# A hybrid decoder step on one core: the Mixer in four single-tile groups, decode attention in slots of its own

## The chip, the cores and the metric

The kernel runs on one core of a Trainium2 chip. The metric is the device time of one execution in microseconds (us), and the figure for a kernel is the median of its timed runs. The profile is one further execution, recorded by the hardware profiler. A core has TensorE (PE; PEld is its weight load), VectorE (DVE), ScalarE (ACT), GpSimd (POOL) and SyncE (SP). Transfers run on 16 DMA engines, whichever engine issues them.

## What is computed

One layer for 512 prompt tokens (four tiles of 128) and 32 sample tokens (8 sequences of 4, called PT in the code). The Mixer is a parallel pair of branches: stick-breaking attention and retention. Sample tokens attend over 4096 past positions in a paged cache. A PEER expert block follows: eight heads pick 16 of 16384 experts for every token, and each picked expert is one row of `peer_u` and one of `peer_v` (1024 floats each). At the end a gate adds a per-layer embedding.

```
def mixer_inputs(x, pos, norm_g, w_in, q_g, k_g):
    h = rms_norm(x, norm_g)
    proj = h @ w_in
    ...
def peer_block(h, w_q, sub_keys, u_tab, v_tab):
    q = (h @ w_q).reshape(T, PEER_HEADS, 2, PEER_HALF)
    s = jnp.einsum('thcd,hcnd->thcn', q.astype(F32), sub_keys.astype(F32))
    ...
    u = u_tab[e]
    act = jax.nn.gelu(jnp.einsum('thkd,td->thk', u, h).astype(F32))
    return jnp.einsum('thk,thkd->td', (g * act).astype(h.dtype), v_tab[e])
def merge_and_channel(...):
    y_a = o_a ... @ w_a_up
    y_b = ob ... @ w_b_up
    merged = jax.nn.sigmoid(ga_pre) * y_a + jax.nn.sigmoid(gb_pre) * y_b
    x = x + merged @ w_out
    x = x + peer_apply(rms_norm(x, norm_ffn_g), ...)
    gate = jax.nn.sigmoid(rms_norm(x, norm_ple_g) @ w_ple_gate)
    return x + gate * (p_emb @ w_ple)
```

## The kernel before

The work has two strands. The **expert strand** has 34 slots: one for each of the eight heads of a prompt tile (4 x 8), and two for the sample, whose 32 rows fill 128 partitions with four heads at once. A slot gathers 16 blocks of 128 rows of `peer_u` and 16 of `peer_v` into a ring of 16 buffers (`gather`, L2009, issued by POOL; 512 KB each). For a U block VectorE takes the dot products with the token's row (`dve_dots`, L1917); only then may a V block overwrite that buffer. PE multiplies the V blocks with their weights (`pe_weigh`, L1998, four steps a slot), and only after a step may the next slot's U blocks overwrite its four buffers. VectorE finds the top 16 of a head two slots ahead (`dve_topk`).

The **Mixer strand** has groups of tiles: group 0 has tile 0, group 1 has tile 1 and the sample, group 2 has tiles 2 and 3. A group passes through the stages N (norm), Q (attention inputs), A (prompt attention), D (decode attention, group 1 alone), R (retention inputs), T (retention), G (gate), M (merge), O (output and second norm) and K (expert queries and scores). Group 0 runs before the first slot. It uses the gather ring's memory as its own, and POOL waits for its K stage. The others run between the steps of the expert strand: each stage is a generator on each engine that yields a due time, counted in slots, and the engine's program places all steps that are due ahead of the next expert step (`Background.until`, `when`, `stage_times`). `GROUP_SLOT` gives group 1 the slots -0.5 to 5.9 and group 2 the slots 6.02 to 15.9. All engines' steps of one unit have the same due time, so in each queue a step that waits for another engine stands at the same place as the step that it waits for, and everything behind it in that queue waits too.

Weights come from SyncE in blocks of 512 x 512 floats (`load_weights`, L439) into three buffers, 44 blocks for a group, each used by all the tiles of a group (`project`, L453; `pe_queries`, L1031). The pages of the cache also come from SyncE, one load for each page with its number read from a table (`page`, L2030; `load_pages`, L2035); two units of keys and two of values are held, and a unit is four pages of each. PE turns keys (L749), multiplies them with the queries and weighs values (L812). The last stage of all is the gate, one for each tile and one for the sample, in slots 18 to 34 (`pe_gating`).

Of the kernel before, what the change touches and what calls it, by code (L numbers as in the profile page):

```python
# [7 lines left out]
F32 = mybir.dt.float32  # L8
# [6 lines left out]
P = 128  # L15
# [90 lines left out]
class Group:  # L106


    def __init__(self, no, tiles, sample, earlier, heads):
        self.no, self.tiles, self.sample = no, tiles, sample  # L110
        self.items = tiles + [PT] * sample
        self.n = len(self.items)
        self.n0 = earlier
        self.nt = len(tiles)
        self.width = P * self.nt + NS * sample
        self.heads = heads
        self.steps = H // heads
# [5 lines left out]
    def order(self, blocks):  # L123

        out = []
        for c in range(blocks):
            for t in self.tiles:
                out.append((c, t))
            if self.sample and c:
                out.append((c - 1, PT))  # L130
        if self.sample:
            out.append((blocks - 1, PT))
        return out

    def begin(self, j):
        return P * max(0, j - self.tiles[0])

    def reach(self, j):
        return self.nt * P - self.begin(j)
# [5 lines left out]
GROUP_OF = {t: g.no for g in GROUPS for t in g.items}  # L145
# [13 lines left out]
END = F_AT + 10328  # L159
SB_AT = END - 10 * 256  # L160


def memory_of(q):

    f = F_AT
    if q == 1:
        b = KV_AT + 2048
        return dict(hT=f, QT=f + 1280, QTs=f + 1792, KTs=f + 1920, Vs=f + 2048,
                    X0=f + 2560, JUNK0=f + 5632,
                    SQ=f + 2560, QG=f + 3584, QK=f + 4608, PARTS1=f + 6144,  # L170
                    Z=f + 2560, E=f + 6656, oaT=f + 9296,
                    QBT=b, KBT=b + 640, SD=b + 1280, QS=b + 1536, KD=b + 1792,
                    KB=f + 2560, VB=f + 3584, RC=f + 5632, RS=f + 6656, QR=f + 7680, PARTS4=f + 8704,
                    JUNK5=f + 8704, SB=f + 5632, QM=f + 7680, KM=f + 1280, QSs=f + 2304, SDs=f + 2432,
                    OBT=b, GATE=f + 5632, PARTS6=f + 6656,
                    SG=f + 2560, M=f + 3584, MTMP=f + 7680, PARTS7=f + 8704,
                    MT=b, X=f + 5632, H2=f + 3584, GAIN=f + 7680, SQ8=f + 2560, hT2=b, PARTS8=f + 8704,
                    KEYS=f, KEYT=f + 2560, QP=f + 4608)
    b = KV_AT if q else RING_AT
    out = dict(hT=f, X0=f + 2048, JUNK0=f + 4096,  # L180
               QT=f + 2048, SQ=f + 3072, QG=f + 4096, QK=f + 5120,
               oaT=f + 3072, Z=f + 4096, E=f + 5888,
               QBT=b, KBT=b + 1024, KB=b + 2048, QR=b + 3072, VB=f + 4096, RC=f + 2048, RS=f + 6144,
               SD=f + 2048, QS=f + 2304, KD=f + 2560, JUNK5=f + 6144,
               OBT=b, GATE=f + 6144, SG=f + 2048, M=f + 4096, MTMP=f + 6144,
               MT=b, X=b + 2048, H2=f + 4096, GAIN=f + 2048, SQ8=f + 6144, hT2=b,
               KEYS=f, KEYT=f + 2048, QP=f + 6144)
    if q == 0:
        out.update(Z=RING_AT + 8192, E=RING_AT + 9216)
    return out  # L190
# [13 lines left out]
def stage_times():  # L204
# [9 lines left out]
    for t in GATE_ORDER:  # L214
        lo, hi = GATE_SLOT[t]
        out[t, "L"] = (lo, (hi - lo) / 6)
# [2077 lines left out]
```

## Time and profile before

| | us |
|---|---|
| median of three timed runs | 2877.15 |
| the runs | 2869.53 to 2877.79 |
| profiled run | 2866.99 |
| its span, first to last instruction | 2865.0 |
| busy PE / DVE / POOL / ACT | 1831.4 / 1312.3 / 1227.7 / 493.1 |

The transfers of that run are 896 MB at a mean of 313 GB/s. A share of the DMA engines is the mean over all 16; it reads up to 1.03 here. A busy PE is not one at its peak, since matmuls are pipelined. A wait is put down to what came last by the profile.

### The profile page before, as it was taken

To read this page: it belongs to the slowest core of one execution; us is meant where nothing else is said; L and a number is where in the kernel's file an instruction comes from. 1 tells how busy PE (TensorE), PEld (TensorE's weight loads), DVE (VectorE), ACT (ScalarE), POOL (GpSimd) and SP (SyncE) were. 2 spreads that over 40 slices of the span, in tenths; PEclk is the share of its full clock that TensorE was granted. 3 is DMA by queue.
4 is the path that set the end of the run, shared out by engine and by line. 5 is a ranking of instruction groups with operands and counts; after the bars stand their busy time and mean duration, and the time that the engine had idled before them with its cause. 6 is when DMAs were issued, how large, how long until landed. Compare 5 with 4: busy or idle time off the path is not lost.

```text
span 2865.0 us, 32111 instructions
## 1 busy us (share of the span) xinstructions
PE 1831.4 (64%) x10812; PEld 932.5 (33%) x10812; DVE 1312.3 (46%) x3316; ACT 493.1 (17%) x1044; POOL 1227.7 (43%) x1172
## 2 busy tenths in 40 slices
PE   5985567676667688876756879887626553235334
PEld 2454244444444243235334333335401110001001
DVE  1113432222222344242557655455557767667753
ACT  2111234333333012011122021011001110001001
POOL 0003431021012142222645655457487767777772
PEclk8997788788888678888978989999857766567666
DMA  5777688899799876777876989899999999999994
GB/s 180 263 248 226 255 295 290 260 315 339 241 310 348 292 274 250 293 248 254 284 280 233 362 300 361 338 343 352 365 364 402 409 373 394 357 410 410 409 408 176
DMA packets 328694, 896.09 MB, mean 313 GB/s; under 512 B 34194, under 2 KB 43571, under 8 KB 328403
## 3 DMA queue, kind: packets, MB, share of 16 engines
q0 software_dynamic: 160512, 580.99, 54.1%
q1 hardware_dynamic: 165762, 307.14, 31.5%
q10 hardware_dynamic: 2256, 5.90, 0.5%
q8 instruction: 88, 1.44, 0.2%
q14 instruction: 76, 0.61, 0.1%
HBM read 878.70 MB, written 15.20 MB: 312 GB/s over the span
## 4 chain that ended last, share of the span: by engine, by line
PE 25%; POOL 17%; DMA 16%; SPq 12%; issue 10%; DVE 6%; ACT 2%; DVEq 0%; ACTq 0%; POOLq 0%
POOL arena L2009 17%; PE ps L453 10%; SPq L2030 6%; SPq L2035 6%; PE ps L1998 4%; DMA arena<-in_w_in_dram 3%; PE ps L1031 3%; DMA arena<-in_cache_k_dram 3%; DMA arena<-in_peer_w_q_dram 2%; DMA arena<-in_peer_v_dram,arena 2%; DMA arena<-in_peer_u_dram,arena 2%; DVE arena L1917 2%; DMA arena<-in_w_b_up_dram 2%; PE ps L749 1%; PE ps L706 1%
## 5 line engine op out<-in xcount | busy, mean ns | idle before, releaser
L2009 POOL DMA_INDIRECT arena<-in_peer_u_dram,arena x544 | 577.7, 1062 | 900.1 <-PE ps L1998 734.6
L2009 POOL DMA_INDIRECT arena<-in_peer_v_dram,arena x544 | 608.3, 1118 | 446.4 <-DVE arena L1917 280.8
L1917 DVE CUSTOM_DVE_ANT_0 arena<-arena 128x1024 f32<-128x1024 f32 x544 | 654.2, 1222 | 284.5 <-DMA arena<-in_peer_u_dram,arena 270.7
L1998 PE MATMUL ps<-arena 128*32 128x512 f32 x2176 | 353.3, 785 | 486.4 <-DMA arena<-in_peer_v_dram,arena 390.7
L453 PE MATMUL ps<-arena 128*128 128x512 f32 x1152 | 551.6, 634 | 92.0 <-DMA arena<-in_w_in_dram 42.7
L453 PEld LDWEIGHTS ps<-arena 128*128 128x128 f32 x1152 | 227.1, 203 | 403.7 <-issue 294.7
L1998 PEld LDWEIGHTS ps<-arena 128*32 128x32 f32 x2176 | 75.9, 131 | 715.9 <-issue 614.1
L749 PE MATMUL ps<-arena 128*128 128x128 f32 x1024 | 187.6, 345 | 140.9 <-DMA arena<-in_cache_k_dram 124.4
L749 PEld LDWEIGHTS ps<-arena 128*128 128x128 f32 x1024 | 146.8, 175 | 203.6 <-DMA arena<-in_cache_k_dram 158.0
L1211 ACT ACTIVATE arena<-ps 128x512 f32<-128x512 f32 x256 | 145.4, 596 | 297.1 <-PE ps L749 296.7
L1031 PE MATMUL ps<-arena 128*128 128x128 f32 (+2 forms) x768 | 143.5, 343 | 49.4 <-DMA arena<-in_peer_w_q_dram 49.4
L2006 POOL DMA_DIRECT2D arena<-h_for_experts x80 | 41.5, 534 | 244.5 <-DVE arena L348 244.5
L1031 PEld LDWEIGHTS ps<-arena 128*128 128x128 f32 x768 | 123.1, 207 | 65.5 <-DMA arena<-in_peer_w_q_dram 51.9
L812 PE MATMUL ps<-arena 128*32 128x512 f32 x512 | 83.8, 731 | 55.4 <-DMA arena<-in_cache_v_dram 55.4
L760 PE MATMUL ps<-arena 128*32 128x128 f32 x2048 | 84.6, 317 | 0.2 <-ACT arena L1211 0.2
L640 PE MATMUL ps<-arena 128*128 128x128 f32 (+1 forms) x280 | 46.2, 313 | 51.7 <-DVE arena L1466 30.9
L1809 DVE COPY arena<-ps 128x128 f32<-128x128 f32 x64 | 17.0, 288 | 130.7 <-PE ps L1012 130.7
L1074 PE MATMUL ps<-arena 128*128 128x512 f32 (+1 forms) x160 | 72.2, 605 | 0.0
L760 PEld LDWEIGHTS ps<-arena 128*32 128x32 f32 x2048 | 63.5, 128 | 18.0 <-ACT arena L1211 10.1
L698 PE MATMUL ps<-arena 64*128 64x128 f32 (+1 forms) x112 | 29.8, 447 | 57.9 <-DVE arena L1515 51.2
L640 PEld LDWEIGHTS ps<-arena 128*128 128x128 f32 (+1 forms) x280 | 37.1, 168 | 77.6 <-issue 44.2
L1590 DVE COPY arena<-ps 128x1 f32<-128x1 f32 x16 | 2.5, 159 | 129.3 <-PE ps L786 129.3
(219 smaller groups left out, 1747.7 us busy)
## 6 DMA issues: line engine op xcount, KB each, us to landing
arena<-in_w_in_dram SPq DMA_DIRECT2D x78, 1024.0 KB, 7.4
arena<-in_cache_k_dram SPq DMA_DIRECT2D x256, 256.0 KB
arena<-in_cache_v_dram SPq DMA_DIRECT2D x256, 256.0 KB, 3.6
arena<-in_peer_w_q_dram SPq DMA_DIRECT2D x24, 1024.0 KB, 8.6
arena<-in_w_b_up_dram SPq DMA_DIRECT2D x12, 1024.0 KB, 10.1
arena<-in_w_out_dram SPq DMA_DIRECT2D x12, 1024.0 KB, 7.1
arena<-h_for_experts POOLq DMA_DIRECT2D x80, 128.0 KB, 9.5
arena<-in_peer_u_dram,arena POOLq DMA_INDIRECT x544, 9.8
```

Of the source, the lines that this page charges most:

```text
L453: last = pe.matmul(bank[0:rows(t), :], x[:, c, g.at(t)], weight(pe, g.no, name, c), start=(c == 0), stop=(c == nd - 1))
L640: last = pe.transpose(bank[:, k * P:k * P + n], src[0:n, k * P:(k + 1) * P], ident[0:n, 0:n])
L749: last = pe.transpose(ps[:, hp % 2, k * P:(k + 1) * P], KP[i % 2][:, k, hp * P:(hp + 1) * P], ident)
L760: last = pe.matmul(ps[32 * k:32 * k + 32, 2, r * P:(r + 1) * P], Qb[:, p // 2 % 2, hp, :], KPT[:, r % 2, hp, k * P:(k + 1) * P], start=(hp ...
L812: last = pe.matmul(ps[32 * k:32 * k + 32, 3, :], AdT[:, r, 32 * k:32 * k + 32], VP[i % 2][:, k, :], start=(m == 0 and r == 0 and k > 0), s ...
L1031: last = pe.matmul(bank[:, 0:g.width], w[:, (nb % 4) * P:(nb % 4 + 1) * P], a["hT2"][:, c, :], start=(c == 0), stop=(c == DC - 1))
L1211: act.activation(KPT[:, i % 2, hp, :], ps[:, hp % 2, :], ACT.Copy).then_inc(keys_kept, 1)
L1917: dve.tensor_tensor_reduce(ring[j], ring[j], HREP[:, g, :], 1.0, 0.0, ALU.mult, ALU.add, A16[:, p, 4 * g + a:4 * g + a + 1]).then_inc(u_us ...
L1998: last = pe.matmul(ps[32 * g:32 * g + 32, V_SUM + n, :], DG[:, p, 4 * g + a, :], ring[4 * a + g][:, n * 512:(n + 1) * 512], start=(first_o ...
L2009: pool.indirect_dma_start(ring[j], None, table, bass.IndirectOffsetOnAxis(ap=IDX[:, i % 2, 4 * g + a:4 * g + a + 1], axis=0)).then_inc(row ...
L2030: return sp.value_load(table[0:1, at:at + 1], min_val=0, max_val=ins["cache_k"].shape[1] - 1)
L2035: sp.dma_start(dst[:, k, :], pages[bass.ds(page(u // 4, u % 4, k), 1)].rearrange("a p d -> p (a d)")).then_inc(landed, 16)
```

## The change

- Four groups of one prompt tile each (0, 1, 2, and 3 with the sample), and a fifth without a tile that finishes the sample after its decode attention: `au`, `wo` and `wq` products, norm and expert scores. The sample's gated retention product and its sigmoids are stored to memory in group 3 and read back in group 4.
- Decode attention becomes a stage of group 4, due in slots 22.02 to 28.9, with the sample's merge, output and queries in 28.95 to 29.95. Groups 1, 2 and 3 are due in -0.5 to 5.95, 6.02 to 13.95 and 14.02 to 21.95.
- The sample's two expert slots move from 16 and 17 to the end (32, 33). The five gates move to slots 30.1 to 33.9.
- Steps of one unit get due times of their own on each engine: PE first, ACT and DVE half a unit or more later, and the steps that use their results a unit after that. Several steps move from DVE to ACT: evacuation of the turned merge and second norm, and of the scores.
- Group 0 no longer uses the ring's memory; top-k, softmax and index of slots 0 and 1 lie inside its K stage. POOL waits for the first stored h rows in place of the end of K.
- Values and the decode work areas use the weight buffers' memory, so weights of group 4 are loaded after D.
- Weights: a group's blocks are loaded for one tile instead of up to two. The norm's gain is loaded at the group's start.

```
-GROUPS = [Group(0, [0], 0, 0, 4), Group(1, [1], 1, 1, 4), Group(2, [2, 3], 0, 3, 1)]
-BLOCKS = [(0, range(0, 8)), (1, range(8, 16)), (PT, range(16, 18)), (2, range(18, 26)), (3, range(26, 34))]
+for items_, late_, heads_ in (([0], [0], 4), ([1], [1], 4), ([2], [2], 2), ([3, PT], [3], 2), ([], [PT], 2)):
+    GROUPS.append(Group(len(GROUPS), items_, late_, heads_, list(GROUPS)))
+BLOCKS = [(0, range(0, 8)), (1, range(8, 16)), (2, range(16, 24)), (3, range(24, 32)), (PT, range(32, 34))]
...
-    b = KV_AT if q else RING_AT
...
+STAGE_UNITS = {"N": (3.0, lambda g: g.n + 1), "Q": (8.0, lambda g: len(g.order(3)) + 4), "A": (6.0, lambda g: g.steps + 4),
+               "R": (8.0, lambda g: len(g.order(4)) + 4), "T": (2.5, lambda g: RH + 12 * g.sample + 3),
+               "G": (8.0, lambda g: len(g.order(2)) + 4), "M": (6.0, lambda g: 8 + 6 * g.sample + 3 if g.n else 5),
+               "O": (6.0, lambda g: 7), "K": (3.5, lambda g: 2 * PEER_H + 3), "D": (5.5, lambda g: 80)}
...
-GATE_ORDER = [0, 1, PT, 2, 3]
-GATE_SLOT = {0: (18.02, 20.0), 1: (20.1, 22.0), PT: (22.1, 24.0), 2: (27.1, 30.0), 3: (33.7, 33.9)}
-GROUP_SLOT = {0: (-2.0, -1.0), 1: (-0.5, 5.9), 2: (6.02, 15.9)}
+GATE_ORDER = [0, 1, 2, 3, PT]
+GATE_SLOT = {0: (30.1, 31.0), 1: (31.0, 32.0), 2: (32.0, 32.9), 3: (32.9, 33.5), PT: (33.7, 33.9)}
+PARTS_OF_TIME = [([(0, s) for s in "NQARTGMOK"], -2.0, -1.0), ([(1, s) for s in "NQARTGMOK"], -0.5, 5.95),
+                 ([(2, s) for s in "NQARTGMOK"], 6.02, 13.95), ([(3, s) for s in "NQARTGMOK"], 14.02, 21.95),
+                 ([(4, "D")], 22.02, 28.9), ([(4, s) for s in "MOK"], 28.95, 29.95)]
...
-        VP = [mem(KV_AT + 6144 + 2048 * k, 4, 512) for k in range(2)]
+        VP = [mem(W_AT + 2048 * k, 4, 512) for k in range(2)]
...
         def act_merge(act, g):
...
+                if c % 2 == 0 and g.n:
+                    yield when(q, "M", begins(pr, n) + 0.9)
...
         def dve_merge(dve, g):
...
+            if not g.n:
+                dve.wait_ge(ms_in, 32)
+            for n, c, t in products(g):
+                yield when(q, "M", begins(pr, n) + 1.3)
...
         def act_queries(act, g):
...
+            def keep_scores(nb):
+                bank = wait_full(act, s_use[nb])
+                freed(act.activation(score_area(t)[:, nb // 2, nb % 2, :], bank[:, 0:P], ACT.Copy), s_use[nb])
...
             @block.sync
...
                     load_weights(sp, q, "gb1", 0)
-                    if q == 2:
+                    if g.sample:
                         sp.wait_ge(t_state, RH * PT)
                         sp.dma_start(outs["ret_prompt"][0, 0].rearrange("h d e -> d h e"), ST).then_inc(ret_stored, 16)
+                        states()
...
+                    load_weights(sp, q, "bu0", 0)
+                    drained(q, "G", "pe", "act", "dve")
+                    load_late_x(g)
+                    load_weights(sp, q, "wo0")
                     if g.sample:
...
+                        sp.wait_ge(m_product, product_no(g, 3, PT))
+                        sp.dma_start(md[0], a["M"][0:NS, 1, :]).then_inc(ms_stored, 16)
...
+                sp.wait_ge(table_in, 16)
+                load_cache()
+                g = GROUPS[4]
+                drained(4, "D", "pe", "act", "dve")
+                sp.dma_start(AREA[4]["M"][0:NS, 0, :], md[0]).then_inc(ms_in, 16)
+                sp.dma_start(AREA[4]["SGA"][0:NS, :], md[1]).then_inc(ms_in, 16)
+                load_weights(sp, 4, "au1", 0)
...
             @block.gpsimd
             def _(pool):
-                for who in ("pe", "act", "dve"):
-                    past(pool, who, 0, "K")
-                pool.wait_ge(xd_stored, 16 * GROUPS[0].n)
-                pool.wait_ge(h2_stored, 16 * GROUPS[0].n)
-                load_h_rows(pool, 0, 0)
+                pool.wait_ge(h2_stored, 16)
+                for g in range(4):
+                    load_h_rows(pool, 0, g)
...
             @block.vector
...
                 mixer = Background(dve_mixer(dve))
+                mixer.until(when(0, "K", 5))
+                dve_topk(dve, 0)
+                mixer.until(when(0, "K", 8))
+                dve_topk(dve, 1)
                 mixer.until(-0.9)
-                dve_topk(dve, 0)
-                dve_topk(dve, 1)
-                mixer.until(-0.3)
                 dve_dots(dve, 0, lambda j: None)
```

## Rows read from the trace of the kernel before

**Rows 1.** The page: DMA busy tenths and GB/s in 40 equal slices.
```profile
DMA  5777688899799876777876989899999999999994
GB/s 180 263 248 226 255 295 290 260 315 339 241 310 348 292 274 250 293 248 254 284 280 233 362 300 361 338 343 352 365 364 402 409 373 394 357 410 410 409 408 176
```
**Rows 2.** Windows, all engines; the first line names the columns.
```profile
core 0: us, PE busy (x) PEld busy (x) DVE busy (x) ACT busy (x) POOL busy (x), PEclk, DMA share, GB/s
0.00:254.00 254.00, 194.23 (x750) 111.55 (x750) 44.84 (x124) 40.41 (x89) 2.38 (x8) 0.91 0.65 216
254.00:361.00 107.00, 58.93 (x264) 27.43 (x257) 51.59 (x133) 22.86 (x43) 53.91 (x45) 0.71 0.78 272
361.00:973.00 612.00, 413.03 (x4166) 265.60 (x4162) 164.76 (x426) 205.43 (x404) 99.21 (x96) 0.79 0.88 296
973.00:1350.00 377.00, 300.41 (x1391) 148.33 (x1391) 136.10 (x323) 50.18 (x118) 112.39 (x96) 0.84 0.75 271
1350.00:1785.00 435.00, 317.25 (x1373) 160.78 (x1374) 251.23 (x658) 79.22 (x155) 234.73 (x208) 0.87 0.84 303
1785.00:1989.00 204.00, 165.61 (x686) 80.08 (x685) 110.64 (x277) 24.34 (x49) 113.81 (x112) 0.92 0.94 348
1989.00:2055.00 66.00, 49.91 (x276) 39.02 (x276) 25.53 (x59) 4.18 (x13) 31.01 (x31) 0.87 0.97 347
2055.00:2120.00 65.00, 17.30 (x134) 4.41 (x133) 42.73 (x129) 1.49 (x8) 47.96 (x50) 0.62 1.02 367
2120.00:2653.00 533.00, 232.02 (x1340) 70.70 (x1340) 372.65 (x939) 54.37 (x134) 405.35 (x401) 0.67 1.02 392
2653.00:2818.00 165.00, 51.00 (x352) 12.35 (x352) 108.02 (x248) 2.75 (x16) 126.00 (x128) 0.61 1.03 408
2818.00:2865.00 47.00, 31.77 (x102) 12.29 (x98) 4.21 (x7) 7.83 (x16) 0.94 (x1) 0.75 0.14 56
```
**Rows 3.** Instructions of L749 and L812: duration ns min/median/max, first and last start.
```profile
L749 PE MATMUL ps<-arena x1024: 272/327/477, 365.5 to 922.1; 128*128 128x128 f32 x171
...
L812 PE MATMUL ps<-arena x512: 589/617/1062, 434.7 to 969.5; 128*32 128x512 f32 x171
```
**Rows 4.** Timeline of SP in decode: start us, us, instruction.
```profile
604.45 3.64 SPq L2035 DMA_DIRECT2D arena<-in_cache_k_dram  x4
608.85 3.63 SPq L2035 DMA_DIRECT2D arena<-in_cache_v_dram  x4
```
**Rows 5.** Waits of SP's queue, 361 to 973: us in total, times, longest.
```profile
SPq L2030 <- PE ps L749: 67.8, 13, 39.2
```
**Rows 6.** Waits of all engines, 361 to 973.
```profile
DVE arena L1559 <- PE ps L770: 129.7, 8, 25.9
DVE arena L1590 <- PE ps L786: 129.3, 16, 14.6
```
**Rows 7.** DMA issues: count, KB each, median us to landing.
```profile
arena<-in_w_in_dram SPq DMA_DIRECT2D x78, 1024.0 KB, 7.4
arena<-in_cache_k_dram SPq DMA_DIRECT2D x256, 256.0 KB
...
arena<-in_w_ple_gate_dram SPq DMA_DIRECT2D x2, 2048.0 KB, 23.8
```
**Rows 8.** DMA queue of the gathers: packets, MB, share of 16 engines.
```profile
q0 software_dynamic: 160512, 580.99, 54.1%
```
**Rows 9.** Instructions of L1031 in the ramp, 190 to 250.
```profile
L1031 PE MATMUL ps<-arena x256: 275/275/422, 197.2 to 242.8; 128*128 128x128 f32 x128
```
**Rows 10.** Timeline of POOL: its first h rows, first U and first V gather.
```profile
244.94 2.18 POOL L2006 DMA_DIRECT2D arena<-h_for_experts  x4 [244.48 <-DVE arena L348]
254.69 0.99 POOL L2009 DMA_INDIRECT arena<-in_peer_u_dram,arena  x1 [7.57 <-ACT arena L1974]
...
307.48 17.73 POOL L2009 DMA_INDIRECT arena<-in_peer_v_dram,arena  x1 [26.17 <-DVE arena L1917]
```
**Rows 11.** Instructions of L1031 in group 1, 1234 to 1373.
```profile
L1031 PE MATMUL ps<-arena x256: 299/299/637, 1279.8 to 1347.9; 128*128 128x160 f32 x128
```

More of the change, by code:

```diff
@@ L106, with __init__ @@
 class Group:
[L109 to L115, printed above, removed]
+    def __init__(self, no, items, late, heads, earlier):
+        self.no, self.items, self.late = no, items, late
+        self.tile = items[0] if items else None
+        self.sample = PT in items
+        self.n = len(items)
+        self.n0 = sum(e.n for e in earlier)
+        self.l0 = sum(len(e.late) for e in earlier)
+        self.width = sum(rows(t) for t in items)
         self.heads = heads
-        self.steps = H // heads
+        self.steps = H // heads if items else 0
+        self.h0 = sum(e.steps for e in earlier)
+        self.keys = range(self.tile + 1) if items else range(0)
+        self.zw = heads * P * len(self.keys)
     def at(self, t):
@@ L724, in outputs @@
[L724 to L737 removed]
+                    lo, at = 64 * (hd % 2), k // 2 * P
@@ new lines, in outputs @@
+                    for j in g.keys:
+                        w = (j * hb + k) * P
+                        last = pe.matmul(bank[lo:lo + 64, at:at + P], V[j][:, hd * HD:(hd + 1) * HD], a["Z"][:, h % 2, w:w + P],
+                                         start=(j == 0), stop=(j == g.tile))
+                filled(last, out[h])
+            for x in range(g.steps + 3):
+                yield when(q, "A", x)
+                if x == 0:
+                    wait_free(pe, *plan[q, "Q"][1], *plan[q, "Q"][0].use.values())
+                if x < g.steps:
+                    scores(x)
+                yield when(q, "A", x + 0.4)
+                if 0 <= x - 2 < g.steps:
+                    outputs(x - 2)
+                if 0 <= x - 1 < g.steps:
+                    suffixes(x - 1)
@@ L891, in pe_retention @@
[L891 to L900 removed]
+            sc, ob, st, own = plan[q, "T"]
@@ L971, in pe_output @@
+            if -1 in pr.parts_at:
+                yield when(q, "M", 0)
+                pe_parts(pe, g, pr, 0, source, slice(0, NS))
+            for n in range(len(pr.order)):
+                yield when(q, "M", begins(pr, n))
+                if g.n and n == 1:
+                    wait_free(pe, *plan[q, "G"][1])
+                pe_product(pe, g, pr, n, source, a.get("PARTS7"), cs=None if g.n else slice(0, NS))
         def pe_output(pe, g):
-            q, a = g.no, AREA[g.no]
-            turned, order, use, part, after, turned2 = plan[q, "O"]
+            q, a, t = g.no, AREA[g.no], g.late[0]
```

1556 lines of the change are left out of this document (782 added, 774 removed).

## The prediction

> **What bounds the kernel now.** I read the slices of the page first [rows 1]: the transfer engines are at 5 to 8 tenths while the Mixer runs beside the expert slots and at 9 from the middle on, while the bytes per second climb from 180 to 400. So there are two regimes, and the windows [rows 2] put numbers on them. In the last four slots (2653 to 2818 us, POOL x128 is four times the 32 gathers of a slot) nothing but gathers runs: 165 / 4 = 41 us a slot at DMA share 1.03. That stretch is bound by transfers. Before 1989 us the share is under 1. The idle time of the transfer engines there is length times (1 - share): 107 x 0.22 + 612 x 0.12 + 377 x 0.25 + 435 x 0.16 + 204 x 0.06 = 273 us. From 1989 to 2818 it is nil. The ramp before the first gather takes 254 us, the tail 47 us. So 2865 = 254 ramp + 2291 busy + 273 idle + 47 tail. PE is busy 81% at the most (204 us stretch), so it is no bound over long stretches.
>
> Why do transfers idle? In the decode stretch (361 to 973, [rows 3] for its first and last products) the schedule has put 78 decode units into about three slots: POOL x96 is three slots' gathers in 612 us [rows 2]. SyncE issues the pages without a break: 4 pages each 4.41 us, start to start [rows 4], so the 512 pages [rows 7] take 128 x 4.41 = 564 us of the 612, and it stood waiting for the keys' turns only 68 us [rows 5]. VectorE meanwhile stood 130 us each for two small products of PE [rows 6], and it is VectorE whose dot products let the next gathers go. The three slots' gathers are over long before the slot is.
>
> **The change, part by part.** I make the sum as transfer time plus idle time, against the profiled run (span 2865.0, run 2867.0; the median of the three timed runs, 2877.2, lies 0.35% above it, and about 0.3% is what a measurement of this kernel can tell from no change).
>
> Bytes added. Each group loads 44 weight blocks of 1024 KB [rows 7], 46.1 MB. Three groups become four, and the sample's own last steps (au, wo, wq) load 14 blocks again, 14.7 MB. The sub-keys (1 MB) are loaded five times, not three, and with gains, two stores and two loads of the sample's merge this is some 64 MB. Nothing is removed against it.
>
> Rates at full share, GB/s divided by share [rows 2]: 271/0.75 = 361, 303/0.84 = 361, 348/0.94 = 370, 347/0.97 = 358, 367/1.02 = 360. I take 362 where weights and gathers mix. The decode stretch gives 296/0.88 = 336 with few gathers; with nearly half the bytes gathers, I take 345 of the bounds 336 and 362. Gathers alone: 392/1.02 = 384 to 408/1.03 = 396. In the last slots the engines moved 408 GB/s [rows 2]. The Trainium skill (DMA: Bandwidth & Descriptors, section Bandwidth) says that between HBM and SBUF the HBM side binds at about 358 GB/s for a core; the trace disagrees, and by the page the last four slots of the list below would take 218 us, not 199, and the sum 20 us more.
>
> A slot's gathers are 581 MB [rows 8], less 10.5 MB of h rows, over 34 slots: 16.8 MB. Transfer time after the ramp:
> - tile 1, 6 slots: 100.7 + 46.1 + some 7 small = 154 MB, at 362: 425 us
> - tile 2, 8 slots: 134.2 + 53 = 187 MB: 517 us
> - tile 3 and the sample, 8 slots: 187 + 8.4 of states = 196 MB: 541 us
> - decode, 7 slots: 117.4 + 134.2 of pages = 252 MB, at 345: 730 us
> - slot 29 with merge, output and queries of the sample: 16.8 + 14.7 + 4 = 35.5 MB: 98 us
> - slots 30 to 33 with the gates: 67.1 + 11 = 78 MB, at 392: 199 us
> Sum 2510 us, 219 more than now: 64 MB at 362 is 177, the rest is that slots 18 to 29 lose their undisturbed gathers.
>
> Ramp. Group 0 no longer lies in the gather ring, and the first top-k sits inside its queries' stage. That stage now begins at 197 us and ends at 243 [rows 9]; h rows and first gather follow it at 245 and 255, the first V gather at 307 because VectorE starts group 1 first [rows 10]. With indices put after about 11 of 19 units, the gather starts near 228: a gain of 26, between 0 (if ACT's added score copies hold the stage up) and 50. Tail: 32 rows instead of 128 in the last gate, but one more sum: 45 for 47, bounds 40 and 60.
>
> Idle time. This is what the change is to win. What is late next, and where:
> - Each group begins with a chain of load, square, root, scale, turn on all engines while their queues hold the expert steps behind it: PE's waiting weigh steps hold the U gathers, VectorE's dot products the V gathers. 973 to 1350, which ends in such a boundary, has 94 us idle [rows 2]. I put 15 on each of three boundaries, 45 (bounds 10 and 110).
> - Inside the tile groups each slot has half the steps it has now, and consumers come half a unit later. The two best mixed stretches have 3% and 6% idle; 3% of 1483 is 45 (bounds 0 and 120). PE covers it: the whole Mixer of one tile is 194 us busy in the ramp, with 8 slots' weighing at 51/4 = 13 us it is 57% of 517.
> - Decode: SyncE's 564 us now lies beside 730 us of transfers, so transfers last longest. Only two units of pages are loaded ahead, so a wait of PE for V rows stops SyncE: 4%, 30 (bounds 0 and 95).
> - Slot 29. The weight buffers hold values during decode, so the first block is issued after it, and merge, output, norm and queries are one chain. Queries alone took 46 us in the ramp and 68 beside gathers [rows 9, 11]; six earlier blocks at 7.4 us to landing [rows 7] with their products make 55 more: 101 to 140 us, say 125, so 27 idle past the 98 of transfers.
> - Five gates in 3.9 slots behind a weight load of 23.8 us [rows 7] that now starts only when the last queries are through: 18 (bounds 0 and 60).
> Sum 165 against 273.
>
> Total: 228 + 2510 + 45 + 165 = 2948 span, 2950 as a run. ACT takes over the score and turn copies of VectorE; it is busy a third of decode and less elsewhere, so they cost nothing; were that cover gone, the tile groups' 120 is the bound. The added waits stand in SyncE's queue. In group 3 the states' stores now come ahead of bu0, and the sample's products ahead of wo1, so a late product there holds back a weight block that PE needs next; the wait on table_in holds the first pages. I take them inside the idle terms of the boundaries and tile groups. POOL waits for the same stores per tile, earlier than it needs them, at no cost.
>
> **Rivals.**
> 1. The half unit of distance closes nearly all gaps, as 1989 to 2055 already runs at share 0.97 [rows 2]: idle 60 in all, 2785 + 60 = 2845. It decides once idle falls under 2867 - 2785 = 82 us. Against it: boundaries, slot 29 and gates are serial, and they alone are 90. The Trainium skill (Perfetto Trace Analysis, section Identifying Performance Opportunities) says that regimes with different most-contended engines may gain from interleaving. Read so, moving decode under gathers would give this rival's time; but transfers lead both regimes here, 0.88 and 1.02, so the trace gives it little room.
> 2. Decode and the end turn serial: PE waits longer for V rows, SyncE stops with it, and 564 us grow by some 36 a slot to 816, 56 over my 760; slot 29 and the gates add 40. 3045.
> 3. The due times only sort each queue and the waits stay: idle keeps the share of 1350 to 1989, (70 + 12) / 639 = 13%, so 2311 x 0.13 / 0.87 = 345. 3150.
>
> **How the numbers follow.** Forecast 0.52, rival 1 0.24, rival 2 0.15, rival 3 0.09. The time is the forecast's, 2950. The rates' bounds (355 to 375 for the mix) move it by 40 to 70, the idle terms' bounds by about 100. The range 2820 to 3080 takes in those, rival 2 and most of rival 1, and leaves out the best third of rival 1 and nearly all of rival 3. Faster holds most of rival 1 and a little of the forecast's lower edge: 0.22; same, 0.07; slower, 0.71.
>
> **What would show it.** Right: read bytes near 960 MB in all for 896; DMA share above 0.93 in the tile groups and decode, at 355 to 370 GB/s; first gather near 228; decode stretch near 760 us; slots 30 to 33 near 50 each. Wrong: rates at full share above 380 in the mix, idle under 82, or decode far from 760 in either direction, with SyncE issuing without a break (rival 2's bound) rather than waiting.

## The result and the profile after

The changed kernel takes 2982.1 us (median of 4 runs, 2979.1 to 2987.4) against 2873.3 us of the kernel before on the same chip (4 runs, 2857.9 to 2877.8): ratio 1.039, interval 1.035 to 1.044. It is slower. Its profiled run took 2979.1 us with a span of 2977.0; before, 2867.0 and 2865.0 (the span grew by 112 us).

First the page of the changed kernel: busy tenths of the transfer engines and GB/s in 40 equal slices, then the bytes (before: 896.09 MB). They answer to [rows 1].

```profile
DMA  5879999997999999697969998989989898995892
GB/s 195 271 247 352 331 375 402 350 346 286 333 373 405 380 395 389 244 351 257 399 218 348 355 380 311 319 289 322 359 309 342 300 345 311 335 377 217 302 380 102
DMA packets 360763, 960.27 MB, mean 323 GB/s; under 512 B 35249, under 2 KB 44626, under 8 KB 360466
```

The 9s now begin in the fourth slice, where before they stood together only from slice 27 on, and the nine slices before the last at 357 to 410 GB/s, in which hardly anything but gathers ran, are gone. The load is level, and there is more of it: 64 MB.

Windows of the changed kernel, by stage, with the columns of [rows 2] (stretch, length, busy time of PE, PEld, DVE, ACT and POOL, clock of PE, DMA share, GB/s). In order: ramp, tile 1, tile 2, tile 3 with the sample in three pieces, decode, the sample's last steps, the last gathers with the gates, tail.

```profile
0.00:229.00 229.00, 182.61 (x646) 99.59 (x647) 45.36 (x136) 43.27 (x99) 8.39 (x21) 0.92 0.72 234
229.00:687.00 458.00, 292.31 (x1477) 150.58 (x1475) 233.59 (x577) 58.39 (x152) 255.34 (x223) 0.82 0.96 364
687.00:1199.00 512.00, 315.17 (x1604) 156.81 (x1604) 277.43 (x702) 67.30 (x164) 291.75 (x270) 0.78 0.97 365
1199.00:1440.00 241.00, 150.59 (x807) 72.28 (x806) 129.24 (x318) 42.14 (x81) 119.99 (x113) 0.79 0.81 293
1440.00:1543.00 103.00, 59.03 (x268) 31.74 (x265) 49.12 (x120) 9.10 (x34) 41.60 (x36) 0.58 0.83 304
1543.00:1824.00 281.00, 195.42 (x1045) 97.38 (x1043) 133.65 (x338) 42.03 (x100) 145.60 (x128) 0.84 0.92 354
1824.00:2589.00 765.00, 481.16 (x4552) 287.92 (x4552) 263.89 (x688) 204.78 (x420) 223.31 (x218) 0.74 0.90 318
2589.00:2742.00 153.00, 99.46 (x480) 64.98 (x480) 48.06 (x113) 13.62 (x43) 60.44 (x55) 0.56 0.81 300
2742.00:2915.00 173.00, 99.54 (x425) 38.04 (x426) 90.86 (x216) 35.23 (x78) 108.60 (x112) 0.77 0.94 345
2915.00:2977.00 62.00, 45.52 (x150) 13.62 (x148) 8.25 (x14) 9.50 (x19) 0.00 (x0) 0.87 0.11 40
```

Counted as the prediction counts, length times (1 - share), the transfers idle for 18 + 15 + 46 + 17 + 22 + 76 + 29 + 10 = 233 us between ramp and tail, against 273 before. (The shares are read to 0.01, so each of these totals is good to some 10 us.) The busy time is 2977 - 229 - 62 - 233 = 2453, against 2291. So the 112 us are: ramp -25, busy transfers +162, idle -40, tail +15.

Decode, which answers to [rows 3] and [rows 5]: first and last start of the score transposes (L772) and value products (L843) of the changed kernel, then what SP waited for from 1824 to 2589 (us in total, times, longest).

```profile
L772 PE MATMUL ps<-arena x1024: 272/325/478, 1832.9 to 2528.8; 128*128 128x128 f32 x171
L843 PE MATMUL ps<-arena x512: 592/868/1063, 1931.2 to 2581.3; 128*32 128x512 f32 x171
SPq L2098 <- PE ps L772: 155.5, 36, 10.0
SPq L2098 <- PE ps L843: 21.6, 9, 8.7
```

From the first transpose to the last value product are now 748 us; before they were 604. SP waits for free page buffers 177 us, where it waited 68 for the transposes before: it no longer sets the pace alone (e11 and e12 below).

### The profile page after: what moved, and what is told of

Its sections match the earlier page's. It is cut to its first block, busy times and chain, and to the rows that moved or that the text cites. A ratio compares the mean times of both kernels' runs of the same rounds, so it can differ in the third digit from the quotient of the medians.

```text
span 2977.0 us, 33590 instructions
## 1 busy us (share of the span) xinstructions
PE 1920.8 (65%) x11444; PEld 1012.9 (34%) x11444; DVE 1279.5 (43%) x3220; ACT 525.4 (18%) x1184; POOL 1255.0 (42%) x1172
## 2 busy tenths in 40 slices
DMA packets 360763, 960.27 MB, mean 323 GB/s; under 512 B 35249, under 2 KB 44626, under 8 KB 360466
## 3 DMA queue, kind: packets, MB, share of 16 engines
q0 software_dynamic: 160512, 580.99, 51.8%
## 4 chain that ended last, share of the span: by engine, by line
DMA 26%; PE 25%; SPq 7%; issue 4%; DVE 4%; POOL 4%; ACT 2%; DVEq 0%; ACTq 0%; POOLq 0%
DMA arena<-in_cache_v_dram 6%; PE ps L451 5%; DMA arena<-in_w_in_dram 4%; POOL arena L2061 4%; PE ps L2050 4%; SPq L2098 4%; PE ps L1040 3%; DMA arena<-in_cache_k_dram 3%; DMA arena<-in_peer_w_q_dram 3%; SPq L2103 3%; DMA arena<-in_peer_u_dram,arena 3%; PE ps L772 2%; PE ps L1085 2%; PE ps L843 2%; DMA arena<-in_w_out_dram 1%
## 5 line engine op out<-in xcount | busy, mean ns | idle before, releaser
L2061 POOL DMA_INDIRECT arena<-in_peer_u_dram,arena x544 | 592.2, 1089 | 1125.1 <-PE ps L2050 949.8
L2061 POOL DMA_INDIRECT arena<-in_peer_v_dram,arena x544 | 622.1, 1144 | 341.8 <-DVE arena L1971 183.5
L451 PE MATMUL ps<-arena 128*128 128x512 f32 x1152 | 578.0, 658 | 130.7 <-DMA arena<-in_w_in_dram 67.7
L2050 PE MATMUL ps<-arena 128*32 128x512 f32 x2176 | 324.4, 725 | 134.3 <-DMA arena<-in_peer_v_dram,arena 98.8
L451 PEld LDWEIGHTS ps<-arena 128*128 128x128 f32 x1152 | 235.3, 211 | 462.9 <-issue 337.3
L772 PE MATMUL ps<-arena 128*128 128x128 f32 x1024 | 188.1, 344 | 173.8 <-DMA arena<-in_cache_k_dram 144.8
L1040 PE MATMUL ps<-arena 128*128 128x128 f32 (+1 forms) x1280 | 204.0, 321 | 108.7 <-DMA arena<-in_peer_w_q_dram 108.7
L772 PEld LDWEIGHTS ps<-arena 128*128 128x128 f32 x1024 | 149.4, 177 | 259.2 <-DMA arena<-in_cache_k_dram 155.6
L1040 PEld LDWEIGHTS ps<-arena 128*128 128x128 f32 x1280 | 192.2, 236 | 128.1 <-DMA arena<-in_peer_w_q_dram 111.4
L2050 PEld LDWEIGHTS ps<-arena 128*32 128x32 f32 x2176 | 70.6, 126 | 310.5 <-issue 270.6
L843 PE MATMUL ps<-arena 128*32 128x512 f32 x512 | 96.1, 832 | 107.6 <-DMA arena<-in_cache_v_dram 106.9
L666 PE MATMUL ps<-arena 128*128 128x128 f32 (+1 forms) x280 | 47.8, 319 | 150.2 <-DVE arena L1525 88.0
L1989 DVE TENSOR_SCALAR arena<-arena 128x16 f32<-128x16 f32 x34 | 6.6, 194 | 224.9 <-ACT arena L2037 224.9
L783 PE MATMUL ps<-arena 128*32 128x128 f32 x2048 | 94.9, 344 | 1.9 <-ACT arena L1229 1.9
L461 PE MATMUL ps<-arena 128*32 128x512 f32 x288 | 47.8, 664 | 32.0 <-DMA arena<-in_w_a_up_dram 17.9
L1461 ACT ACTIVATE arena<-ps 128x128 f32<-128x128 f32 (+1 forms) x80 | 20.7, 261 | 269.8 <-PE ps L1040 269.7
```

Source lines behind the costliest of these rows:

```text
L451: last = pe.matmul(bank[0:rows(t), :], x[:, c, cs], weight(pe, g.no, name, c), start=(c == 0), stop=(c == nd - 1))
L772: last = pe.transpose(ps[:, hp % 2, k * P:(k + 1) * P], KP[i % 2][:, k, hp * P:(hp + 1) * P], ident)
L783: last = pe.matmul(ps[32 * k:32 * k + 32, 2, r * P:(r + 1) * P], Qb[:, p // 2 % 2, hp, :], KPT[:, r % 2, hp, k * P:(k + 1) * P], start=(hp ...
L843: last = pe.matmul(ps[32 * k:32 * k + 32, 3, :], AdT[:, r, 32 * k:32 * k + 32], VP[i % 2][:, k, :], start=(m == 0 and r == 0 and k > 0), s ...
L1040: last = pe.matmul(bank[:, 0:n], w[:, (nb % 4) * P:(nb % 4 + 1) * P], a["hT2"][:, c, :], start=(c == 0), stop=(c == DC - 1))
L2050: last = pe.matmul(ps[32 * g:32 * g + 32, V_SUM + n, :], DG[:, p, 4 * g + a, :], ring[4 * a + g][:, n * 512:(n + 1) * 512], start=(first_o ...
```

## The experiments

Each is compared with runs of the kernel before on the same chip (medians 2871 to 2877 us), and stage by stage in its profile. The time of the changed kernel is 2982 throughout; since the medians of the kernel before differ by up to 6 us from chip to chip, a difference of that size between it and a run below says nothing. The theory was the prediction's account: in the changed kernel transfers bind the tile groups and decode, so the added bytes cost their transfer time; in the kernel before, SP's page issues pace decode. The rival: the order of the steps sets the time and transfers fill it.

### e1: half of the weight bytes, over half of the partitions

```
-sp.dma_start(wbuf[k % W_BUFS], weight_source(...))
+upper = P // 2 if W_HALVES[k][0] in (1, 2, 3) else P
+sp.dma_start(wbuf[k % W_BUFS][0:upper], weight_source(...)[0:upper])
```

> The changed kernel, but the weight blocks of groups 1 to 3 load 64 of their 128 partitions (the rest keeps what group 0 left there): about 69 MB fewer, near the 64 MB that the change added, with the same instructions. What is left out is half of the weights of 24 of 33 tiles. Theory (the tile groups stand at a busy share of 0.96 and 0.97, so a byte there costs its full transfer time): 69 MB at about 370 GB/s = 185 us off, 2800 us, groups 1 and 2 about 50 to 65 us shorter each. Rival (the half-unit offsets and the lockstep of mixer and turns set the time, transfers only fill it): under 60 us off, 2920 us or more, and the busy share in groups 1 and 2 falls to about 0.85 at nearly unchanged lengths.

Measured: 2972.0 us, ratio 1.035 (1.032 to 1.039): 10 us for 69 MB, so the theory's 185 failed. Yet the rival's sign, a falling share, is absent too. Windows of tile 1 and tile 2 in e1:

```profile
229.00:678.00 449.00, 284.13 (x1442) 143.97 (x1442) 233.08 (x577) 58.08 (x151) 236.59 (x220) 0.81 0.98 318
678.00:1183.00 505.00, 303.71 (x1599) 150.98 (x1600) 276.45 (x702) 66.66 (x161) 279.17 (x268) 0.80 0.98 323
```

The transfer engines are as busy as ever, at 318 GB/s in place of 364. The queues tell why a byte became dearer. Queue, packets, MB, share of 16 engines: first the changed kernel, then e1.

```profile
q0 software_dynamic: 160512, 580.99, 51.8%
q1 hardware_dynamic: 197826, 371.24, 35.5%
...
q0 software_dynamic: 160512, 580.99, 55.8%
q1 hardware_dynamic: 164034, 302.04, 32.1%
```

The same 160512 gather packets took 7.5% longer (0.558 x 2971.7 against 0.518 x 2977), and the hardware queue lost 19% of its bytes but 10% of its time. The half of the partitions that is still written explains the sum. As an estimate, take all 44 blocks of group 1 to fall in tile 1's stretch and all other bytes to spread evenly. In the changed kernel each half takes 364 x 458 / 2 = 83 MB in tile 1, 182 GB/s. In e1 the lower half takes 23 MB of cut weights (44 blocks of 0.52 MB) and half of the remaining 120, again 83 MB, in 449 us: 185 GB/s. Cutting the upper half's bytes left the loaded half as it was. So e1 did not test what it was made for, and e5 repeats it over all partitions.

### e2: steps back on whole units

```
-return lo + one * unit
+return lo + one * (unit if stage == "L" else math.floor(unit))
```

> The changed kernel with the steps put back on whole units in every stage but the memory layers (the group's stages otherwise where they were). Theory (the half-unit spacing is what closed the gaps between producer and consumer, idle 3 to 4% in the tile groups): idle in groups 1 and 2 goes to 8 to 13% as before, 40 to 80 us longer, 3020 to 3060 us. Rival (the spacing of half a unit changes nothing, the gaps closed because four groups bring more transfers per slot): within 15 us of the changed kernel.

Measured: 2975.5 us, ratio 1.035 (1.032 to 1.038), by the rival. Windows of e2: tile 1, tile 2, tile 3 with the sample, decode.

```profile
229.00:696.00 467.00, 298.53 (x1506) 154.16 (x1494) 233.76 (x582) 59.54 (x157) 249.78 (x224) 0.80 0.95 359
696.00:1209.00 513.00, 321.79 (x1603) 156.99 (x1603) 277.14 (x702) 67.51 (x163) 299.52 (x268) 0.77 0.96 364
1209.00:1834.00 625.00, 405.45 (x2116) 200.63 (x2116) 311.48 (x775) 95.44 (x214) 311.75 (x276) 0.78 0.87 322
1834.00:2588.00 754.00, 468.39 (x4522) 275.74 (x4524) 262.39 (x686) 205.60 (x420) 232.31 (x218) 0.76 0.92 322
```

Shares and lengths are those of the changed kernel (0.96, 0.97, 0.86 over 625 us, 0.90) within 2 points and 11 us. The half-unit distance is worth nothing here, neither gain nor loss. Distances of a whole unit stay in e2, so it tests the half unit and not every distance.

### e3 and e4: half-partition pages in the changed kernel and in the kernel before

```
-sp.dma_start(dst[:, k, :], <page>)
+sp.dma_start(dst[0:P if u < 2 else P // 2, k, :], <page>[0:P if u < 2 else P // 2])
```

> The changed kernel, but cache pages from the third unit on load 64 of 128 partitions: about 63 MB fewer in the decode stage, with the same instructions. What is left out is half of every such page. Theory (decode is transfer-bound: busy share 0.90): 63 MB at about 353 GB/s = 178 us off, D from 765 to about 590, total about 2805 us. Rival (decode goes in lockstep with the turns and SP's page issues, whose four pages need 4.41 us): D shrinks by less than 60 us, total 2920 us or more.

> The kernel before with the same edit (64 of 128 partitions of the pages from the third unit on, half of every such page left out). Theory (there SP's issue of the pages bounds decode, 128 groups of four at 4.41 us = 564 of the 612 us): D stays within 30 us of 612, total at least 2835 us. Rival (decode before is bound by transfers or by their landing time): D falls by 100 us or more, total under 2770 us.

Measured: e3 2988.0 us (decode 778, no change in the time); e4 2929.4 us, ratio 1.019 (1.014 to 1.023), 55 us longer with 65 MB less to read. e3 suffers from what e1 showed and says little about decode. e4 says more. SP in decode of e4 (start, length, instructions), then the extents:

```profile
600.08 4.18 SPq L2035 DMA_DIRECT2D arena<-in_cache_v_dram  x4
...
635.72 4.57 SPq L2035 DMA_DIRECT2D arena<-in_cache_k_dram  x4
...
L749 PE MATMUL ps<-arena x1024: 272/417/478, 367.1 to 968.1; 128*128 128x128 f32 x171
L812 PE MATMUL ps<-arena x512: 589/617/1063, 434.4 to 1019.4; 128*32 128x512 f32 x171
```

The two rows are seven groups of four pages apart: 35.64 / 7 = 5.09 us a group. [rows 4] show 4.41 for one group; over twelve from 600.03 to 653.88 us the kernel before took 4.49. At 5.09 the 128 groups take 652 us, at 4.49 575. The extent grew with it, from 604 to 652 us, while the DMA share of decode (366 to 1023) fell to 0.64. Time follows the issue and not the bytes. The expected "within 30 us" was missed because the issue itself became slower. That half of the partitions fills more slowly (e1) is not excluded by e4; e6, over all partitions, settles that.

### e5: half of the weight and page bytes, over all partitions, in the changed kernel

```
+some = 2 if W_HALVES[k][0] in (1, 2, 3) else 4
+sp.dma_start(wbuf[k % W_BUFS][:, 0:some, :], weight_source(...)[:, 0:some, :])
+sp.dma_start(dst[:, k, 0:512 if u < 2 else 256], <page>[:, 0:512 if u < 2 else 256])
```

> The changed kernel with fewer bytes over all 128 partitions: weight blocks of groups 1 to 3 load two of their four row chunks (69 MB fewer) and cache pages from the third unit on load half of their columns (63 MB fewer); half of these weights and pages is left out. Theory (transfers bound the tile groups and decode; halving the partitions saved nothing because the half that is still written carries the same bytes as before): groups 1 and 2 are 55 to 65 us shorter each, decode from 765 to about 590, total 2620 to 2700 us. Rival (pace set by the order of the steps, whatever the bytes): each stage within 15 us, total above 2900 us.

Measured: 2742.8 us, ratio 0.954 (0.951 to 0.957). Windows of e5: tile 1, tile 2, tile 3 with the sample, decode.

```profile
230.00:626.00 396.00, 280.46 (x1478) 146.00 (x1476) 233.74 (x577) 58.52 (x152) 253.32 (x221) 0.83 0.95 361
626.00:1080.00 454.00, 302.33 (x1606) 151.77 (x1606) 277.26 (x702) 67.12 (x163) 291.27 (x269) 0.82 0.96 361
1080.00:1650.00 570.00, 397.99 (x2112) 197.46 (x2112) 310.65 (x775) 93.00 (x212) 316.18 (x279) 0.79 0.85 311
1650.00:2352.00 702.00, 457.25 (x4556) 274.11 (x4555) 262.96 (x683) 204.47 (x422) 228.15 (x219) 0.78 0.75 257
```

The tile groups are 62, 58 and 55 us shorter, 175 in all, with unchanged shares: 69 MB at 376 GB/s (365 / 0.97, tile 2 of the changed kernel) would be 184. There the theory holds: a byte costs its transfer time. In decode it holds by a third: 65 MB less give 63 us, not 178, and the share falls to 0.75, so just behind the transfers, near 700 us, stands another limit. The total lies 43 us above the range that the theory gave, all of it from decode.

### e6: the same two cuts in the kernel before

The diff is that of e5, with groups 1 and 2.

> The kernel before with the same two cuts over all 128 partitions (weights of groups 1 and 2, 46 MB fewer; pages, 63 MB fewer). Theory (decode of before is paced by SP's page issues: four pages 4.41 us start to start with whole pages, about 5.0 us with pages over 64 partitions, and decode grew by as much as that): with the same number of issues the extent of the score transposes and value products stays at 605 us within 20, and only the weights give time, 40 to 120 us, total 2750 to 2830 us. Rival (decode before was bound by transfers or by one half of the partitions): that extent falls by 100 us or more, total under 2680 us.

Measured: 2766.9 us, ratio 0.963 (0.960 to 0.966). Decode of e6 and the two stretches behind it by window, then extents (L750 and L813 are its transposes and value products):

```profile
357.00:948.00 591.00, 402.33 (x4136) 259.94 (x4136) 161.19 (x409) 204.69 (x401) 96.67 (x93) 0.80 0.61 196
948.00:1292.00 344.00, 291.00 (x1388) 143.44 (x1388) 134.90 (x322) 50.27 (x118) 114.14 (x96) 0.86 0.68 239
1292.00:1952.00 660.00, 522.85 (x2342) 276.80 (x2340) 389.82 (x997) 107.82 (x217) 384.00 (x351) 0.90 0.85 307
...
L750 PE MATMUL ps<-arena x1024: 272/326/476, 357.2 to 898.6; 128*128 128x128 f32 x171
L813 PE MATMUL ps<-arena x512: 589/617/1062, 421.6 to 944.2; 128*32 128x512 f32 x171
```

587 us for 604, with the share down from 0.88 to 0.61: decode of the kernel before does not hang on its bytes. SP issued four such pages every 4.55 us (601.00 to 655.64, twelve groups), nearly as whole ones. The 46 MB of weights give most of the 104 us: 33 and 46 in the two stretches behind decode (377 and 706 us before) and 5 in the first slot, about 1.8 us a MB.

### e7: the changed start alone, on the kernel before

```
-b = KV_AT if q else RING_AT       # group 0 leaves the gather ring
+if q == 0: return dict(hT=f, QT=f + 1280, ...)
-mixer.until(-0.9); pe_turn_index(pe, 0); pe_turn_index(pe, 1)
+mixer.until(when(0, "K", 10.4)); pe_turn_index(pe, 0)
+mixer.until(when(0, "K", 13)); pe_turn_index(pe, 1)
...
-pool.wait_ge(h2_stored, 16 * GROUPS[0].n); load_h_rows(pool, 0, 0)
+pool.wait_ge(h2_stored, 16)
+for g in range(4): load_h_rows(pool, 0, g)
```

> The kernel before with the changed kernel's start alone: group 0 off the weight ring, top-k, softmax and index turns of the first tiles inside stage K, GpSimd starting with the first rows. Theory (the start is worth what the first gather shows, 254.69 to 229 us): 20 to 45 us off, about 2835 us. Rival (the time comes back in the first decode slots, which are the longest): within 8 us of the kernel before.

Measured: 2853.0 us, ratio 0.993 (0.991 to 0.996), 18 us, just short of the 20 to 45 expected. Its first gather starts at the time forecast for the change, to be read against 254.69 in [rows 10]:

```profile
227.70 1.43 POOL L2016 DMA_INDIRECT arena<-in_peer_u_dram,arena  x1 [27.05 <-ACT arena L1981]
```

27 us earlier at the start, 16 left in the span: the first slot took 116 us in place of 106.

### e8: two of four value pages from ScalarE's queue, on the kernel before

```
 # SP: for k in range(4)
+for k in range(2 if cache == "cache_v" and u >= 2 else 4):
 # ACT, behind keep_keys(u + 1)
+if 2 <= u - 7 < 4 * PERIODS: load_values(u - 7)     # pages k = 2 and 3, by act.dma_start
```

> The kernel before with two of each unit's four value pages (from the third unit on) issued from ScalarE's queue instead of SP's. Theory (SP's issue paces decode): SP needs 6.6 us a unit in place of 8.8, the extent of score transposes and value products falls from 605 to 480 to 550 us, total 2750 to 2815 us. Rival (the chain from softmax to value products, or transfers, bounds decode just behind SP): extent above 585 us, total within 20 us of the kernel before or above it.

Measured: 2818.3 us, ratio 0.981 (0.978 to 0.984). Decode of e8: window, what SP waited for, extents.

```profile
363.00:916.00 553.00, 381.16 (x4136) 241.56 (x4136) 161.43 (x411) 205.81 (x404) 97.64 (x94) 0.83 0.93 329
SPq L2040 <- PE ps L749: 116.9, 28, 37.4
...
L749 PE MATMUL ps<-arena x1024: 272/273/477, 363.9 to 866.1; 128*128 128x128 f32 x171
L812 PE MATMUL ps<-arena x512: 589/617/1062, 432.0 to 910.4; 128*32 128x512 f32 x171
```

The extent is 547 us for 604, in the range forecast; the total is 3 us above its range. With e4 and e6 this shows that SP's issue paced decode of the kernel before. The gain stops because the share is now 0.93 and SP has begun to wait, 117 us for the transposes instead of 68.

### e9: e7 and e8 together

> The kernel before with both edits that gave time alone: the changed start and two of four value pages from ScalarE's queue. Theory (they lie in different stretches, so they add: 18 and 53 us): 2800 us, 0.975 of the kernel before. Rival (the decode slots are now near full transfers, 0.93, so the start's gain is lost again): 2812 to 2820 us, no better than the value pages alone.

Measured: 2795.9 us (5 runs), ratio 0.973 (0.970 to 0.976). The two gains add at the least: 18 + 53 = 71 by the runs alone, 81 measured. This is a whole kernel and beats both, the changed one by 6%.

### e10: the added bytes alone, on the kernel before

```
 sp.dma_start(wbuf[k % W_BUFS], weight_source(...))
+if W_HALVES[k][0] > 0:
+    sp.dma_start(spare[n], weight_source(...)[:, 0:3, :]).then_inc(again_in, 16)
```

> The kernel before with added transfers alone: behind each weight block of groups 1 and 2, SP copies three quarters of it once more, from DRAM to DRAM, 69 MB in all (the changed kernel moves 64 MB more than the kernel before); nobody waits for these copies until the end. Theory (bytes in the tile groups are paid for nearly in full, 1.9 us a MB by the run with half the bytes): 100 to 150 us longer, about 3000 us, as slow as the changed kernel. Rival (the idle transfer time in these groups, a busy share of 0.75 and 0.88, takes them up): less than 50 us longer.

Measured: 2939.7 us, ratio 1.023 (1.020 to 1.026), 63 us, 74 by the spans: between the two expectations. The two stretches behind decode, first in the kernel before (the first of them is the fourth row of [rows 2], 377 us at 0.75), then in e10:

```profile
1350.00:2056.00 706.00, 533.42 (x2338) 280.29 (x2338) 388.40 (x994) 107.75 (x217) 380.30 (x351) 0.88 0.88 320
...
977.00:1377.00 400.00, 307.95 (x1388) 151.51 (x1388) 135.42 (x321) 50.22 (x118) 112.74 (x96) 0.82 0.87 330
1377.00:2120.00 743.00, 538.27 (x2342) 282.65 (x2340) 389.83 (x997) 107.71 (x217) 383.89 (x351) 0.86 0.93 349
```

They grew by 23 and 37 us while the shares rose from 0.75 to 0.87 and from 0.88 to 0.93. At 362 GB/s 69 MB would be 191 us. The two stretches paid 60; their idle time fell by about 75 (179 to 104, length times (1 - share)); the rest is that the mix moved faster, 375 to 379 GB/s at full share where it had 361 to 364. So a megabyte of these copies costs about 1 us in the kernel before. The copies go to DRAM and not to SBUF, and nobody waits for them: the weights of e6, which are used, gave 1.8 us a MB in the same stretches, and those of e5 175 / 69 = 2.5 in the changed kernel.

### e11 and e12: the value pages of e8, on the changed kernel and on e5

The diff is that of e8. In e12 the ScalarE pages are half as wide too.

> The changed kernel with two of four value pages issued from ScalarE's queue. Theory (decode there stands at a busy share of 0.90 and carries more gathers than before, so transfers leave at most 76 us, and SP waits 215 us in it, so SP's issue is not what is late): decode falls by less than 30 us, total 2950 to 2985 us. Rival (SP's issue paces this decode too, as in the kernel before, where the same edit took 58 us off): decode falls by 45 to 76 us, total 2905 to 2935 us.

> The changed kernel with half of the weight bytes of groups 1 to 3 and half of the page bytes (left out as in e5) and two of four value pages from ScalarE's queue, to be read against e5, whose decode took 702 us at a busy share of 0.75. Theory (behind the transfers the changed decode is paced by the turn of PE between its slots' products and the score transposes, which free SP's page buffers, and not by SP's issue): decode stays within 20 us of 702. Rival (with transfers out of the way SP's issue is the limit): decode falls by 45 us or more, total under 2700 us.

Measured: e11 2965.2 us, ratio 1.031 (1.028 to 1.035); e12 2707.1 us against e5's 2742.8. Decode of e11 with its SP waits, then of e12:

```profile
1825.00:2573.00 748.00, 460.43 (x4555) 281.76 (x4554) 263.59 (x685) 203.96 (x422) 227.80 (x219) 0.76 0.91 325
SPq L2109 <- PE ps L772: 247.6, 46, 10.3
...
1649.00:2322.00 673.00, 442.92 (x4556) 268.93 (x4556) 263.63 (x686) 202.82 (x424) 225.95 (x219) 0.80 0.78 266
```

e11 goes with the theory: 17 us off decode, and SP waits 248 us for transposes, where it waited 156. The issue that was worth 57 us before is worth 17 here. e12 lies between the two expectations: decode falls from 702 to 673 us, 29 less. So SP's issue is a part of decode's second limit and not the whole. What the rest is, is not settled: in e12 (1651 to 2331) PE still waits 139 us for key pages while SP waits 182 us for PE, a loop with two page buffers, and no run gave it a third.

## Why the prediction was right, and where it was not

**The direction and the size.** Forecast 2948 us of span, measured 2977. By stretches (forecast: busy and idle terms together; tile groups' 45 us split 13, 16, 16):

| stretch | forecast | measured |
|---|---|---|
| ramp | 228 | 229 |
| tile 1 | 453 | 458 |
| tile 2 | 548 | 512 |
| tile 3 with the sample | 572 | 625 |
| decode | 760 | 765 |
| sample's last steps | 125 | 153 |
| last slots and gates | 217 | 173 |
| tail | 45 | 62 |

The stretches do not hold quite the slots that the forecast gave them: by GpSimd's instructions (1172 in 34 slots, 34.5 a slot) tile 1 holds 6.5 for 6, decode 6.3 for 7, the sample's last steps 1.6 for 1, the last slots 3.2 for 4. So the 765 for 760 of decode is partly luck, and the 173 for 217 of the last slots is no saving; from the start of decode to the last gather the sum is 1102 forecast and 1091 measured.

**Bytes.** 960 MB were forecast and 960.27 moved. That the tile groups pay for them nearly in full is shown by e5.

**Rates.** Term mis-sized: 362 GB/s for the mix. The windows of after give 364 / 0.96 = 379, 365 / 0.97 = 376, 293 / 0.81 = 362, 304 / 0.83 = 366 and 354 / 0.92 = 385, decode 318 / 0.90 = 353 for 345, the last slots 345 / 0.94 = 367 for 392. So 2510 us of busy transfers were 2453. The 385 of one piece lies over the 380 that the prediction named as a sign of being wrong; the share above 0.93 that it named as a sign of being right is found in tiles 1 and 2 alone. Why the mix runs faster than in the rows of before is open.

**Idle.** Term mis-sized the other way: 165 forecast, 233 measured. The first two tile groups took 33 us with their boundaries and were covered well. Two places were not. Decode: 76 for 30. Tile 3 with the sample: 85 for 31, of it 46 + 17 up to 1543, where the sample's extra steps and its states lie. The two errors, 57 us too much and 68 too little, nearly cancel: that the total came closer than its terms is luck.

**The end.** "Slots 30 to 33 near 50 each" failed: the first U gathers of slots 30 to 33 start at 2623, 2750, 2819 and 2865 us, the last gather at 2915, so 127, 69, 46 and 50. The sample's last steps are one chain, as forecast, but of 153 us instead of 125, and they held slot 30. The queries (L1040) took 71 us of it, what stands ahead of them 80, where the forecast had 55 for six blocks. Of the changed kernel: first U gather of slot 31 (start, length, idle before and its releaser), waits from 2589 to 2750, landing times in that stretch, the query products, and the window in which they ran.

```profile
2749.55 0.93 POOL L2061 DMA_INDIRECT arena<-in_peer_u_dram,arena  x1 [56.66 <-PE ps L2050]
...
ACT arena L1461 <- PE ps L1040: 65.6, 15, 11.9
DVE arena L1989 <- ACT arena L2037: 62.1, 2, 61.8
PE ps L461 <- DMA arena<-in_w_a_up_dram: 17.9, 2, 14.0
PE ps L461 <- DMA arena<-in_w_out_dram: 14.1, 3, 5.7
...
arena<-in_w_out_dram SPq DMA_DIRECT2D x4, 1024.0 KB, 25.3
...
L1040 PE MATMUL ps<-arena x256: 195/401/423, 2669.2 to 2739.9; 128*128 128x32 f32 x128
...
2670.00:2742.00 72.00, 61.63 (x316) 54.38 (x315) 8.17 (x17) 3.99 (x21) 17.71 (x18) 0.53 0.59 222
```

GpSimd stood 57 us before slot 31 until a weighing of PE (L2050). That weighing uses a product of VectorE, which waited 62 us for the exponential of ScalarE for the same slot (L2037); in ScalarE's queue this lay behind the copies of the sample's queries (L1461), which waited 66 us for PE. In PE's own queue the weighing lay behind the queries too, which end at 2740. Most of the 28 us lies ahead of the queries. There PE waited 32 us for loads, 14 of them for the first block: the 1 MB loads landed after 16.9 us (`w_a_up`) and 25.3 us (`w_out`), with the transfer share at 1.01 from 2589 to 2670, where the forecast counted 7.4 [rows 7], the median of other weights (`w_in`) over the whole run. The queries come to a little more than the 46 to 68 of [rows 9, 11], although they have 32 columns for 128 and 160: PE was busy 62 of their 72 us at a granted clock of 0.53, near the lower of its two levels (1.2 GHz), and a product took 401 ns; in [rows 9] it took 275 at a granted clock of 0.87 (190 to 250 us of the kernel before). From 2589 to 2670, just before, PE had been busy 38 of 81 us at 0.58. The step that failed is the price of a serial chain, taken from rows in which the transfers were less loaded and the clock was higher.

**The ramp.** The 26 us were forecast to be kept whole. The first gather did start at 228.8, but in e7, where nothing else is changed, 16 to 18 us remain. The idle term should have taken back a third.

**Decode and SP.** The reading of [rows 4 to 6] is shown right by e4, e6 and e8: SP's issue paced decode of the kernel before (at the 4.49 us of twelve groups its 564 us are 575). That transfers would last longest in the new decode is right only in part: e5 finds a second limit near 700 us under the 765, e11 and e12 give SP a share of it.

**The reason given for full tile groups.** The prediction put the low idle there down to shorter slots and consumers that come half a unit later. e2 refutes the second half, for the half unit that was named. e5 shows shares of 0.95 and 0.96 with half of the weight bytes at shorter lengths, so it is not the added bytes that fill the transfers either. What does, the steps of one tile spread over more slots and so more gathers beside them, is argued only; no run split it off.

**What the 112 us are.** Forecast: bytes at full price, 177, less what the idle time gives back. The runs give three prices for the 64 MB. Copies that nobody waits for, put on the kernel before, cost 63 to 74 us (e10), which would leave 40 to 50 to the new order. Weights in use gave 1.8 us a MB in the kernel before (e6), 117 in all, which would leave nothing. In the changed kernel they gave 2.5 (e5), 162 in all, so that the order would have won some 50. That the bytes can account for the loss is thus shown for the changed kernel. Whether the order alone, steps moved under gathers which had run at 408 GB/s [rows 2] in exchange for idle time that falls by only 40, costs or gains is open: no kernel has the new order without the bytes.

**Rivals.** Rival 1 asked for idle time under 82 us and got 233. The Trainium skill's advice behind it (Perfetto Trace Analysis, section Identifying Performance Opportunities) is to interleave regimes that have different most-contended engines. The regimes did level, 0.75 to 0.94 and 1.02 became 0.81 to 0.97, but idle time fell by 40 us only and the 64 MB took more. Of rival 2 the first half is seen, SP stopped 177 us behind PE, but decode did not grow to 816. Rival 3 would have left the tile groups at 13% idle; the first two have 4 and 3, the third, with the sample, 14.

## What to carry to other kernels

Price an added byte by the transfer share of the stretch it falls in and by who waits for it: here it cost about 1 us a megabyte for copies that nobody waits for and 1.8 for weights in use at shares of 0.75 to 0.88, and 2.5 at 0.96. Filling idle transfer time by spreading work has to win more than the bytes it adds; here it did not. Look first for the queue that paces the idle stretch, since moving half of one queue's value pages to another engine gave 53 us where the rearrangement lost 109. Price a serial chain by its own length under the load and the clock it will meet, and ask who stands behind it in each engine's queue.

## What the runs showed of the hardware

A load over 64 of 128 partitions saved hardly any time where transfers bind: 69 MB less for 10 us (e1), with an estimated 182 and 185 GB/s into the lower half before and after, while the same cut over all partitions saved 175 us in the same stretches (e5). The Trainium skill (SBUF — State Buffer, section Door 1: The DMA port swizzle) says that partitions 0 to 63 reach only 8 of the 16 ports, and gives 196 to 218 GB/s for them; the runs agree, at a little less.

SP needed longer to issue such a load: four pages every 5.09 us over 64 partitions (e4) against 4.49 over 128 in the kernel before and 4.55 over 128 with half of the columns (e6), so a kernel paced by SP's queue got slower by reading half as much. No cause for it is shown.
